# One bank and one masked copy per level in a gated linear recurrence

**Profile.** The page is one execution under the profiler, slowest core; times in us unless marked ns, Lnnn a source line. Parts: engine busy times, 40 slices in busy tenths (PEclk is TensorE's granted clock), DMA queues, the critical chain, the costliest instruction groups (busy, mean ns, idle before and its releaser), DMA issues. The chain is left out here.

```text
span 2865.7 us, 56621 instructions
## 1 busy us (share of the span) xinstructions
PE 2635.9 (92%) x23456; PEld 2264.1 (79%) x23456; DVE 1875.6 (65%) x1898; ACT 1216.8 (42%) x1577; POOL 594.2 (21%) x389
## 2 busy tenths in 40 slices
PE   7899999999799999999857776999999999699998
PEld 6687888888587788888757676898989999578887
DVE  4755553555756554455468888999999999644443
ACT  5333333434233333333301222888888888411110
POOL 1522222222522322222165453000000000000000
PEclk9999999999899999999989999999999999899999
DMA  7335553333334553333255542333223310522221
GB/s 317 132 121 151 169 162 89 97 109 96 133 125 138 170 169 115 99 96 110 75 208 178 178 143 69 116 105 105 84 82 105 105 46 17 206 96 88 88 88 44
DMA packets 235380, 345.73 MB, mean 121 GB/s; under 512 B 10240, under 2 KB 174464, under 8 KB 216192
## 3 DMA queue, kind: packets, MB, share of 16 engines
q1 hardware_dynamic: 234688, 341.70, 36.7%
q10 hardware_dynamic: 448, 0.53, 0.1%
HBM read 220.55 MB, written 121.63 MB: 119 GB/s over the span
## 5 line engine op out<-in xcount | busy, mean ns | idle before, releaser
L592 PE MATMUL b_ps<-hc_hi,w 128*128 128x512 f32 x3584 | 931.3, 396 | 39.4 <-DVE u L735 19.4
L592 PEld LDWEIGHTS b_ps<-hc_hi,w 128*128 128x128 f32 x3584 | 667.1, 189 | 179.7 <-issue 24.9
L592 PE MATMUL b_ps<-hc_lo,w 128*128 128x512 f32 x1792 | 486.4, 394 | 0.0
L735 DVE TENSOR_TENSOR u<-b_ps,u 128x512 f32<-128x512 f32 x320 | 220.3, 689 | 349.1 <-PE b_ps L592 348.9
L592 PEld LDWEIGHTS b_ps<-hc_lo,w 128*128 128x128 f32 x1792 | 340.8, 190 | 74.1
L1485 DVE TENSOR_TENSOR_SCAN run<-akeep,later_row 128x1024 f32<-128x1024 f32 x144 | 320.7, 2269 | 3.0 <-ACT akeep L1454 3.0
L1454 ACT ACTIVATE akeep<-z_ps 128x1024 f32<-128x1024 f32 x272 | 279.5, 1028 | 74.2 <-PE z_ps L1367 74.2
L1485 DVE TENSOR_TENSOR_SCAN run<-akeep,run,later_row 128x1024 f32<-128x1024 f32 x128 | 293.2, 2332 | 8.8 <-ACT akeep L1454 8.7
L1444 ACT ACTIVATE wt<-t_ps 128x1024 f32<-128x1024 f32 x272 | 279.3, 1027 | 25.2 <-PE t_ps L1381 23.7
L391 POOL TENSOR_TENSOR w_sum<-w_raw 128x512 f32<-128x512 f32 x64 | 86.8, 1356 | 922.5 <-PE b_ps L592 478.5
L1397 PE MATMUL o_ps<-wt,ad 128*64 128x128 f32 x4352 | 267.9, 276 | 0.0
(11 more groups left out here) (164 smaller groups left out, 3301.4 us busy)
## 6 DMA issues: line engine op xcount, KB each, us to landing
w_raw<-in_w_in SPq DMA_DIRECT2D x64, 1024.0 KB, 6.0
o<-s_o SPq DMA_DIRECT2D x16, 1024.0 KB, 6.4
h_raw<-in_w_ada SPq DMA_DIRECT2D x8, 1024.0 KB, 8.4
xg<-in_x SPq DMA_DIRECT2D x4, 2048.0 KB, 15.7
s_gq<-u SPq DMA_DIRECT2D x32, 256.0 KB, 4.9
s_gf<-u SPq DMA_DIRECT2D x32, 256.0 KB, 3.8
s_gk<-sg SPq DMA_DIRECT2D x32, 256.0 KB, 4.2
s_qhi<-sg SPq DMA_DIRECT2D x32, 256.0 KB, 4.5
```

The source lines that it names most:

```text
L592: mm = nc.tensor.matmul(bank[:, :], wt[:, n % 2, j, k * P:(k + 1) * P], ht[:, j, k * 512:(k + 1) * 512], start=(j < 4 and c == 0), stop=(c ...
L735: nc.vector.tensor_tensor(dst, bank[:, :], add, ALU.add).then_inc(sum_ready, 1)
```

**Starting point.**

| | before |
|---|---|
| time, median of 3 runs | 2867.55 us (2866.84 to 2870.86) |
| profiled execution: time / span | 2867.44 / 2865.7 us |
| mean granted TensorE clock | 0.974 |
| busy: TensorE, its weight loads, VectorE, ScalarE, GpSimd | 92%, 79%, 65%, 42%, 21% |
| L1016, matmuls of levels 0 to 6 | 3584 records, 1438.9 to 1745.2 us |
| L1147, masked copies | 96, median 734 ns |
| L1160, products of the queries (128x1024, by `htot`) | 48, median 1888 ns, 1326 to 2950 |
| L1101, products of the keys (128x1024, by `htot`) | 48, median 2256 ns, 1907 to 3409 |
| window 1435 to 1760 us: busy TensorE, VectorE, GpSimd | 225.37, 266.06, 189.08 of 325 us; clock 0.93 |

**Task.**

```python
diff = b_[:, :, :, None, :] - b_[:, :, None, :, :]
decay = jnp.where(causal, jnp.exp(jnp.where(causal, diff, 0.0)), 0.0)
scores = jnp.einsum('bhtd,bhsd,bhtsd->bhts', q_, k_, decay)
b_last = b_[:, :, -1, :]
o = (jnp.einsum('bhts,bhsv->bhtv', scores, i_)
     + jnp.einsum('bhtd,bhdv->bhtv', q_ * jnp.exp(b_), state))
k_dec = k_ * jnp.exp(b_last[:, :, None, :] - b_)
state = jnp.exp(b_last)[..., None] * state + jnp.einsum('bhsd,bhsv->bhdv', k_dec, i_)
```

**Patch.** At levels 1 to 6 TensorE multiplies the keys by the later query blocks only: 32 of the 64 columns of each half chunk, gathered with a stride. The results of all 16 chunks then fit in one bank, so each level and head has one bank instead of two, and one masked copy of 128x512 instead of two; its target and its mask are the later blocks, picked with a stride. At level 6 ScalarE's two copies per bank become two in all, of twice the width. Level 0 stays as it is, and so do step 7 and what follows. The banks are handed out in another order.

```diff
-        BANKS = [2 if s < NLEV - 1 else 4 for s in range(STEPS)]
-        HOME = [2 * (s % 2) if s < NLEV - 1 else 0 for s in range(STEPS)]
+        BANKS = [2] + [1] * (NLEV - 2) + [4] * (STEPS - NLEV + 1)
+        HOME = [0, 2, 3, 0, 1, 2, 3] + [0] * (STEPS - NLEV + 1)
...
+        def later_blocks(v, j):
+
+            return v.rearrange("p c (b s m) -> p c b s m", s=2, m=1 << j)[:, :, :, 1, :]
...
-                                    if s < NLEV - 1:
+                                    if 0 < s < NLEV - 1:
+                                        for c in range(TB):
+                                            for h in range(2):
+                                                half = slice(c * P + h * HB, c * P + (h + 1) * HB)
+                                                late = q[:, 2 * u + e, half].rearrange("p (b s m) -> p b s m", s=2, m=1 << (s - 1))[:, :, 1, :]
+                                                mm = nc.tensor.matmul(ps[e][b][h * HB:(h + 1) * HB, c * HB // 2:(c + 1) * HB // 2], k[:, e, half],
+                                                                      late, start=True, stop=True)
+                                        mm.then_inc(mm_ready[e], 1)
+                                        continue
+                                    if s == 0:
...
-                                        dst = near[:, e, 8 * (b - HOME[s]):8 * (b - HOME[s]) + 8, :]
-                                        nc.vector.copy_predicated(dst, mask[:, s, :].unsqueeze(1).to_broadcast([P, 8, HB]),
-                                                                  ps[e][b][:, :].rearrange("p (c n) -> p c n", c=8)).then_inc(bank_free[e][b], 1)
+                                        if s == 0:
+                                            dst = near[:, e, 8 * (b - HOME[s]):8 * (b - HOME[s]) + 8, :]
+                                            nc.vector.copy_predicated(dst, mask[:, s, :].unsqueeze(1).to_broadcast([P, 8, HB]),
+                                                                      ps[e][b][:, :].rearrange("p (c n) -> p c n", c=8)).then_inc(bank_free[e][b], 1)
+                                        else:
+                                            m_ = 1 << (s - 1)
+                                            which = mask[:, s, :].unsqueeze(1).to_broadcast([P, TB, HB])
+                                            nc.vector.copy_predicated(later_blocks(near[:, e, :, :], s - 1), later_blocks(which, s - 1),
+                                                                      ps[e][b][:, :].rearrange("p (c b m) -> p c b m", c=TB, m=m_)).then_inc(bank_free[e][b], 1)
```

More of the change, by code:

```diff
@@ L1049, in _ @@
                                     if s == 6:
-                                        src = ps[e][b][:, :].rearrange("p (c n) -> p c n", c=8)
-                                        dst = near[:, e, 8 * (b - HOME[s]):8 * (b - HOME[s]) + 8, :]
-                                        nc.scalar.activation(dst[0:32, :, 32:64], src[0:32, :, 32:64], ACT.Copy)
-                                        nc.scalar.activation(dst[64:96, :, 32:64], src[64:96, :, 32:64],
+                                        src = ps[e][b][:, :].rearrange("p (c n) -> p c n", c=TB)
+                                        nc.scalar.activation(near[0:32, e, :, 32:64], src[0:32, :, :], ACT.Copy)
+                                        nc.scalar.activation(near[64:96, e, :, 32:64], src[64:96, :, :],
                                                              ACT.Copy).then_inc(bank_free[e][b], 1)
@@ L1070, in _ @@
                                     act.wait_ge(bank_free[e][3], count(i, u, TURN[STEPS][3], TURN[s + 1][3] + 1))
-                                    act.wait_ge(bank_free[e][1], count(i, u, TURN[STEPS][1], TURN[s + 1][1] + 1))
+                                    act.wait_ge(bank_free[e][2], count(i, u, TURN[STEPS][2], TURN[s + 1][2] + 1))
                                     whole = sc[:, e, :].rearrange("p (c n) -> p c n", c=TB)
```

**Predicted.** It took GpSimd's and VectorE's products taking turns, not VectorE's load, to pace the levels. Gains of 2.2 us and 0.4 us in each of 4 rounds, summed as about 3.5 us, gave 2864 us, 8 in 10 between 2855 and 2874.

**After the run.** About level: a run takes 0.49% more time than it did.

The kernel became slower: 2879.73 us in the median of 6 runs (2877.82 to 2883.8), against 2867.39 us (6 runs, 2863.32 to 2870.86). The medians differ by 12.3 us; the ratio on record is 1.0049, with an interval of 1.0039 to 1.0059 (11 to 17 us). The profiled execution shows 11.6 us: its span is 2877.3 us against 2865.7, its mean granted TensorE clock 0.961 against 0.974.

A forecast was written before the change was run, and what follows sets the result against it.

The forecast's parts named there:

- the sum: Levels of the gated linear part: 2.2 us from dropped copies plus 0.4 us in each of 4 rounds, given as about 3.5 us.
- end early for the next wait: TensorE's half-column matmuls in the levels: help only where a round starts its first level, 0.4 us in each of 4 rounds.
- the strongest way to a slower kernel: Behind the levels: TensorE granted less clock, transposes and products start slowly; 3 us a round, 12 us less the gain, 2876 us.
- VectorE's relief: Levels: one of two masked copies goes; about half of 0.11 us a step comes through, 40 x 0.055 = 2.2 us.
- the 40 copies that go: One of two masked copies in 5 levels x 2 heads x 4 rounds = 40 steps: 27 us of VectorE time.
- seem to take turns: Level 4: VectorE's query product spends its first 0.72 us beside GpSimd's key product, gets little done; both share something.
- the 27 us that would have come if VectorE were the limit: Levels: if VectorE set the pace, the whole 27 us would come, 2840 us; one chance in ten.

**Why the prediction was wrong.**

The forecast was 2864 us, with 8 chances in 10 between 2855 and 2874; the kernel took 2879.73 us, 1.0049 times the time before. Two causes made it slower, about 11 of the profile's 11.6 us, and neither was in the sum (whose terms, 2.2 and 4 x 0.4 us, make 3.8 us and not 3.5; that decides nothing).

**Main cause: the place of the attention's code on TensorE, about 7 us.** TensorE waits for one bank a level instead of two, and its linear loop comes out 8 instructions shorter, so the loop of the attention behind it lies 8 instructions earlier. Behind each of its two jumps back TensorE then stands still twice (2.68 and 2.30 us at the first) instead of once (2.69 us), and the attention grows from 646.7 to 653.6 us. With 8 idle instructions put back ahead of the attention, the attention took 645.8 us and the kernel 2868.26 us; with the same ones behind the attention nothing was gained (654.4 and 2879.67 us). The kernel before, unchanged but for 248 idle instructions ahead of the attention, went to 653.8 us. This is the first step of the forecast that failed: it added up only the stage that the diff rewrites, and put the rest of the kernel at nothing without a reason; a loss of 6.9 us came from there. The queue that loads instructions moved two packets more wherever the changed kernel stalled twice (186 against 184, of 3.01 MB / 184 = 16.4 KB each), and at the first jump each stall begins with the start of such a packet (1987.53 and 1990.71 us). By the Trainium skill, "Runtime: NRT & Kernel Launch", section "Instruction fetch mechanics", code is fetched in blocks of 16 KiB, which are 256 instructions, and a taken jump to code that isn't at hand forces a fetch before the engine goes on; the trace agrees, with 16.4 KB a packet and a stall of 2.7 us. Code 8 instructions earlier acts like code 248 later, which would be the same place within a block of 256; other places weren't tried, so the 256 isn't shown by these runs.

**Second cause: TensorE's clock in the levels, about 4 us in the profile.** The forecast said that matmuls of half the columns "end early for the next wait" and help 0.4 us in each of four rounds, which it called a guess. This is the second step that failed: instead of a gain of 1.6 us there was a loss of 4.0. At the full clock 64 records of 32 columns take 2.06 us, of 64 columns 2.08 us; the loads of their weights, as many as before, are busy for 1.98 us of it. By the Trainium skill, "TensorE: Matmul & The Clock Gate", section "Wait — 56ns, not 53.3ns?", matmuls don't start closer than about 25 ns however few the columns; here a record takes 2.06 us / 64 = 32 ns. But TensorE streams half the columns, and its granted clock in the four stretches of levels 1 to 7 falls from 0.93, 0.95, 0.94 and 0.96 to 0.67, 0.74, 0.81 and 0.85. At the lower level, 1.2 GHz, 64 records take 3.63 us, which is more than the 2.98 us in which a step of one head (multiply, copy, scale) goes round at the full clock. TensorE becomes the limit, and the stretches grow from 185.9 to 189.9 us. With 64 columns streamed again and everything else of the change kept, clock (0.89 to 0.96) and stretches (186.0 us) were back; with 32 columns alone, put into the kernel before, the stretches took 193.3 us. The forecast did name a lower clock as the strongest way to a slower kernel, at 2876 us, but put it behind the levels, into transposes that start slowly. It acts within them: the first 16 records of the transposes behind the second round took 1.97 us, and 1.96 before.

**What the forecast had right: VectorE's relief is worth next to nothing.** It allowed 2.2 us for the 40 copies that go, because VectorE's product of the queries and GpSimd's product of the keys seem to take turns. From one query product to the next at level 4 it is 2.98 us with one copy and was 2.97 with two; 17.6 us of copies went, and the query products took 15.7 us of them back. With the columns and the place of the code both put right, the kernel took 2866.95 us, ratio 1.0001 (0.9992 to 1.0010). So even 2.2 us can't be shown, and the 27 us that would have come if VectorE were the limit are ruled out. What the two products take turns at was not tried. The count of 27 us was also too high: at levels 1 and 2, where the copy picks single elements or pairs, it takes 1.3 us, as long as the two it replaces.

**What stays open.** The two causes don't add up to the single medians. Going back to 64 columns gained 0.0029 of the time in the changed kernel, but 0.0010 with the code's place mended; mending the place gained 0.0038 or 0.0019. Each ratio has an interval of about 0.0010 to either side, so part of this is noise. Part of it is that the point at which the clock rises differs from run to run: the stretches of the same linear code summed to 189.9, 187.4 and 190.0 us in three profiles. Whether the place of the code has a hand in that was not tried. And 1.9 us of the profile's loss lie at the jump back of the linear loop, a stretch that took 39.6 to 42.1 us over all the kernels in no order that fits either cause. In the changed kernel's profile the first 118 matmul records behind that jump took 5.26 us at a granted clock of 0.68, and 3.71 us at 1.00 before; with idle instructions behind the attention, where this code is the same, they took 3.71 us, so this too differs from run to run.

**What to carry to other kernels.**

Taking work from a busy engine gains only what its next limit allows, and a step without the work, found elsewhere in the same trace, shows the bound beforehand (2.86 us without a copy, 2.97 with two). Where a loop jumps back, compare the stalls behind the jump before and after any change that alters the number of instructions ahead of it, in stages the diff doesn't touch too. And when fewer columns leave the number of matmuls and weight loads as it is, read the granted clock of that stretch before counting on any gain.

**What the runs showed of the hardware.**

- A jump back of the attention's loop on TensorE costs one stall of 2.7 to 2.8 us, or two (2.6 to 2.9 and 2.3 to 2.9 us), by the place of the code: 8 instructions decide 7 us over two jumps. That is more than the two added stalls of 2.3 us; VectorE's running sum waits for what TensorE delivers, 5.87 instead of 2.40 us at the first jump.
- The granted clock follows the columns: with the same 64 records a step, over all the kernels, the first stretch was granted 0.84 to 0.93 with 64 columns and 0.66 or 0.67 with 32, the other three 0.93 to 0.96 and 0.67 to 0.86. At the lower level the 64 records of 32 columns take 3.63 us, where 64 columns at the full clock took 2.08.
- A masked copy of 128x512 on VectorE takes about 0.70 us where the picked blocks are 4 elements or longer, and 1.3 us at single elements and pairs.
